# SiLU computed whole on ScalarE, and another order of the first loads, in a two-layer hybrid decoder

**Profiler page.** The page is one execution under the profiler, slowest core; times in us unless marked ns, Lnnn a source line. Parts: engine busy times, 40 slices in busy tenths (PEclk is TensorE's granted clock), DMA queues, the critical chain, the costliest instruction groups (busy, mean ns, idle before and its releaser), DMA issues.

```text
span 2055.4 us, 39427 instructions
## 1 busy us (share of the span) xinstructions
PE 2006.7 (98%) x15891; PEld 1900.3 (92%) x15891; DVE 1295.2 (63%) x1889; ACT 832.3 (40%) x1211; POOL 226.5 (11%) x374
## 2 busy tenths in 40 slices
PE   7999999999999999999999999999999999999995
PEld 7999999999999999999999999999888888888884
DVE  5564546675555553344654476666788888888887
ACT  4412333443432322233222316434555555555554
POOL 0002431010000000000023411100200000000021
PEclk9999999999999999999999999999999999999998
DMA  5233348567322232322253385543876777777685
GB/s 185 80 104 118 117 155 279 167 184 278 107 93 93 92 93 87 99 83 93 63 167 103 101 288 184 179 134 124 288 269 233 272 261 263 249 269 270 234 313 187
DMA packets 110721, 357.54 MB, mean 174 GB/s; under 512 B 14760, under 2 KB 18928, under 8 KB 110328
## 3 DMA queue, kind: packets, MB, share of 16 engines
q1 hardware_dynamic: 88472, 282.13, 40.7%
q0 software_dynamic: 22128, 73.67, 10.7%
HBM read 309.91 MB, written 46.29 MB: 173 GB/s over the span
## 4 chain that ended last, share of the span: by engine, by line
PE 89%; DVE 5%; ACT 3%; issue 3%; DMA 1%; POOL 0%; ACTq 0%; SPq 0%; DVEq 0%; POOLq 0%
PE ps L1986 60%; PE ps L2322 10%; PE ps L1980 8%; PE ps L2336 4%; PE ps L2324 4%; ACT w_hi L851 2%; DVE w_lo L1238 2%; DVE gsum L1875 1%; DMA raw<-slabs 0%; PE ps L2245 0%; DVE usum L1885 0%; DMA second<-token_slots,order 0%; DVE h_lo L1247 0%; PE ps L2253 0%; DVE rs L1257 0%
## 5 line engine op out<-in xcount | busy, mean ns | idle before, releaser
L1238 DVE TENSOR_TENSOR w_lo<-raw,w_hi 128x1024 fp32r<-128x1024 f32 x320 | 395.8, 1237 | 264.8 <-ACT w_hi L851 262.3
L1986 PE MATMUL ps<-h_hi,w_hi 128*128 128x260 f32 x2544 | 524.5, 287 | 15.0 <-DVE h_lo L1247 13.9
L1986 PE MATMUL ps<-h_hi,w_lo 128*128 128x260 f32 x2544 | 513.1, 283 | 0.0
L1986 PE MATMUL ps<-h_lo,w_hi 128*128 128x260 f32 x2544 | 512.2, 283 | 0.0
L851 ACT ACTIVATE w_hi<-raw 128x1024 fp32r<-128x1024 f32 x320 | 335.0, 1052 | 385.2 <-PE ps L1986 374.5
L1986 PEld LDWEIGHTS ps<-h_hi,w_hi 128*128 128x128 f32 x2544 | 395.1, 189 | 20.2 <-DVE w_lo L1238 13.8
L1986 PEld LDWEIGHTS ps<-h_hi,w_lo 128*128 128x128 f32 x2544 | 392.7, 189 | 0.0
L1986 PEld LDWEIGHTS ps<-h_lo,w_hi 128*128 128x128 f32 x2544 | 392.3, 189 | 0.0
L2322 PE MATMUL ps<-hg,w_hi 128*128 128x320 f32 x1408 | 376.0, 350 | 6.4 <-DVE w_lo L1238 5.4
L2324 PE MATMUL ps<-hg,w_lo 128*128 128x160 f32 x1408 | 333.7, 237 | 0.0
L2322 PEld LDWEIGHTS ps<-hg,w_hi 128*128 128x128 f32 x1408 | 264.2, 188 | 40.2 <-DVE w_lo L1238 32.9
(11 more groups left out here) (383 smaller groups left out, 2551.9 us busy)
## 6 DMA issues: line engine op xcount, KB each, us to landing
raw<-slabs SPq DMA_DIRECT2D x321, 512.0 KB, 3.8
raw_more<-slabs SPq DMA_DIRECT2D x175, 512.0 KB, 4.5
gates_kept<-sq SPq DMA_DIRECT2D x64, 260.0 KB, 2.2
gs<-gates_kept POOLq DMA_DIRECT2D x64, 260.0 KB, 3.7
token_slots<-zeros POOLq DMA_DIRECT2D x1, 9600.0 KB, 35.0
Cs<-ml_C POOLq DMA_DIRECT2D x8, 512.0 KB, 7.2
kb<-mlstm_key_query_rows POOLq DMA_DIRECT2D x8, 512.0 KB, 7.9
qb<-mlstm_key_query_rows POOLq DMA_DIRECT2D x8, 512.0 KB, 9.2
```

Source lines behind the costliest of these rows:

```text
L1238: tt_op(w_lo[:, n % SPL], raw_slab(n), w_hi[:, n % SPL].bitcast(F32), ALU.subtract).then_inc(lo_ready, 1)
L1986: ins = mm(out[:, hf], wgt_part[:, slot, tile], in_part[:, kk, HALF * hf:HALF * (hf + 1)], start=first and not ends and in_part is in_hi, ...
```

**Timings so far.**

| | us |
|---|---|
| median of 3 runs (lowest, highest) | 2057.58 (2056.87, 2058.6) |
| the profiled execution | 2057.02 |
| its span | 2055.4 |
| TensorE busy | 2006.7 |
| VectorE busy | 1295.2 |
| ScalarE busy | 832.3 |
| GpSimd busy | 226.5 |

**Computes.**

```python
def swiglu(h, wg, wu, wd):
    return (jax.nn.silu(h @ wg) * (h @ wu)) @ wd
```

**Patch.** Four things change.

First, the function of `sig` and `msig` is Silu instead of Sigmoid. The multiplications L1673 and L1879 on VectorE go. In the feed-forward `rs` is multiplied with `sig`, and L1671 itself empties the pair; in the experts `msig` is multiplied with `usum`.

Second, SP loads slab 0 ahead of x, and x in three parts of 2, 3 and 3 blocks. Slab 0 is split in two halves with the first two blocks of x between them, and TensorE waits for the second half only at its fifth block.

Third, ScalarE runs a copy of one element as soon as the vectors have landed.

Fourth, `pool_keep` waits until slab 0 has been multiplied.

Besides, some semaphores are merged or go (`act_scaled`, `m_gate`, `tail_table`, and in the routing `first_weighed` and `first_found`).

```diff
-        for i in range(2):
-            half = slice(i * KT // 2, (i + 1) * KT // 2)
-            sp.dma_start(x[:, half], x_in[:, half]).then_inc(x_in_half[i], 16)
-            load(i)
+        load(0)
+        for i, part in enumerate((slice(0, 2), slice(2, 5), slice(5, KT))):
+            sp.dma_start(x[:, part], x_in[:, part]).then_inc(x_in_part[i], 16)
+        load(1)
...
+                pool.wait_ge(slab_done, 1)
                 pool.dma_start(pool_keep, pool_old).then_inc(st_keep, 16)
...
-                act.wait_ge(act_scaled, j * FF_TILES + (t + 1))
-                nc.scalar.activation(sig[:], af[:, t % 2], ACT.Sigmoid).then_inc(sig_ready, 1)
+                act.wait_ge(*evac(of + 2 * t, j))
+                nc.scalar.activation(sig[:], af[:, t % 2], ACT.Silu).then_inc(sig_ready, 1)
...
-            nc.scalar.activation(msig[:], gsum[:], ACT.Sigmoid).then_inc(m_sig, 1)
+            nc.scalar.activation(msig[:], gsum[:], ACT.Silu).then_inc(m_sig, 1)
...
-            act.wait_ge(m_gate, f0 + 1)
-            nc.scalar.activation(msig[0:1, 0:1], eps[0:1], ACT.Sigmoid).then_inc(table_loaded, 1)
+            act.wait_ge(m_act, f0 + 1)
+            nc.scalar.activation(msig[0:1, 0:1], eps[0:1], ACT.Silu).then_inc(table_loaded, 1)
...
-        split_hi(0)
-        for kk in range(KT):
-            gained_hi(0, kk, (x_in_half[kk // 4], 16))
+        nc.scalar.activation(rs[0:1, 1, 0:1], vec[0:1, 0, 0:1], ACT.Copy)
+        act.wait_ge(arrived[0], 16)
+        for half in range(2):
+            part = slice(4 * half, 4 * half + 4)
+            nc.scalar.activation(w_hi[:, 0, part], raw[:, 0, part], ACT.Copy).then_inc(
+                (first_half_hi, hi_ready)[half], 1)
+            gained_hi(0, half, (x_in_part[0], 16))
+        for kk in range(2, KT):
+            gained_hi(0, kk, (x_in_part[(kk + 1) // 3], 16))
...
-                tt_op(halves(af[:, t % 2]), out_ps(o), halves(rs[:, 0]), ALU.mult).then_inc(act_scaled, 1)
-                dve.wait_ge(act_scaled, f)
-                tt_op(rs[:, 1], af[:, t % 2], rs[:, 0], ALU.mult).then_inc(emptied[o % 2], 1)
+                tt_op(halves(af[:, t % 2]), out_ps(o), halves(rs[:, 0]), ALU.mult).then_inc(emptied[o % 2], 1)
                 split_lo(nf + 2 * t + 3, j)
-                dve.wait_ge(*evac(o, j))
                 dve.wait_ge(sig_ready, f)
-                tt_op(rs[:, 1], rs[:, 1], sig[:], ALU.mult).then_inc(gate_done, 1)
+                tt_op(rs[:, 1], sig[:], rs[:, 0], ALU.mult).then_inc(gate_done, 1)
...
-                dve.wait_ge(m_sig, f0 + (f + 1))
-                tt_op(ma[:, f % 2], gsum[:], msig[:], ALU.mult).then_inc(m_gate, 1)
...
-                tt_op(ma[:, f % 2], ma[:, f % 2], usum[:], ALU.mult).then_inc(m_act, 1)
+                dve.wait_ge(m_sig, f0 + (f + 1))
+                tt_op(ma[:, f % 2], msig[:], usum[:], ALU.mult).then_inc(m_act, 1)
```

More of the change, by code:

```diff
@@ L357, in decoder @@
     loaded = sem("loaded")
-    x_in_half = [sem("x_in_half0"), sem("x_in_half1")]
+    x_in_part = [sem(f"x_in_part{i}") for i in range(3)]
+    first_half_hi, first_half_lo = sem("first_half_hi"), sem("first_half_lo")
     arrived = [sem(f"arrived{i}") for i in range(RAW_ALL)]
@@ L372, in decoder @@
     small_copied = sem("small_copied")
-    act_scaled, gate_done = sem("act_scaled"), sem("gate_done")
+    gate_done = sem("gate_done")
     h_hi_ready, h_lo_ready = sem("h_hi_ready"), sem("h_lo_ready")
@@ L430, in decoder @@
     sqrt_table, root_ready, totals_ready = sem("sqrt_table"), sem("root_ready"), sem("totals_ready")
-    first_weighed, first_found, chosen_ready = sem("first_weighed"), sem("first_found"), sem("chosen_ready")
+    chosen_ready = sem("chosen_ready")
     first_gathered, first_hi, first_lo = sem("first_gathered"), sem("first_hi"), sem("first_lo")
@@ L436, in decoder @@
     hg_hi_ready, hg_lo_ready = sem("hg_hi_ready"), sem("hg_lo_ready")
-    m_sum, m_sig, m_gate, m_up, m_act = (sem(n) for n in ("m_sum", "m_sig", "m_gate", "m_up", "m_act"))
+    m_sum, m_sig, m_up, m_act = (sem(n) for n in ("m_sum", "m_sig", "m_up", "m_act"))
     table_loaded, lt_cleared = sem("table_loaded"), sem("lt_cleared")
@@ L442, in decoder @@
     rst_cleared = sem("rst_cleared")
-    y_main, tail_table = sem("y_main"), sem("tail_table")
+    y_main = sem("y_main")
     y_copied, y_stored, all_stored = sem("y_copied"), sem("y_stored"), sem("all_stored")
@@ L1225, in _ @@
                 other_tiles(last_act)
-                nc.scalar.activation(msig[0:1, 0:1], eps[0:1], ACT.Sqrt).then_inc(tail_table, 1)
+                nc.scalar.activation(msig[0:1, 0:1], eps[0:1], ACT.Sqrt)
         last_norm()
@@ L1750, in routing @@
             dve.wait_ge(root_ready, 1)
-            tt_op(first_root[:], sel_t[:, :, 0], rs_col[:], ALU.mult).then_inc(first_weighed, 1)
+            tt_op(first_root[:], sel_t[:, :, 0], rs_col[:], ALU.mult).then_inc(root_ready, 1)
             dve.wait_ge(x_turned, 4)
@@ L1756, in routing @@
             nc.vector.tensor_copy(first_at[:], ps[:, 4, 64:64 + 5 * E].rearrange(
-                "p (t e) -> p t e", e=E)[:, :, 0]).then_inc(first_found, 1)
-            dve.wait_ge(first_found, 1)
-            dve.wait_ge(first_weighed, 1)
+                "p (t e) -> p t e", e=E)[:, :, 0]).then_inc(root_ready, 1)
+            dve.wait_ge(root_ready, 3)
             for i in range(5):
@@ L1944, in _ @@
         dve.wait_ge(vectors_in, 16)
-        split_lo(0)
-        for kk in range(KT):
+        for half in range(2):
+            part = slice(4 * half, 4 * half + 4)
+            dve.wait_ge(*((first_half_hi, hi_ready)[half], 1))
+            tt_op(w_lo[:, 0, part], raw[:, 0, part], w_hi[:, 0, part].bitcast(F32),
+                  ALU.subtract).then_inc((first_half_lo, lo_ready)[half], 1)
+            gained_lo(0, half)
+        for kk in range(2, KT):
             gained_lo(0, kk)
@@ L1997, in slab_to_out @@
         def slab_to_out(n, o, in_hi, in_lo, ready=None, j=0, squares_at=None):
-            slab_ready(n, j)
+            if n:
+                slab_ready(n, j)
+            else:
+                pe.wait_ge(first_half_lo, 1)
             out_free(o, j)
             for kk in range(KT):
+                if n == 0 and kk == KT // 2:
+                    slab_ready(0)
                 if ready is not None:
```

**Predicted.** TensorE, busy 98% of the span, was taken to bound the kernel, so only its waits could be won. Start 4.6 plus feed-forward 0.6 gave 5.2 us off 2057.58, hence 2052.4 us, range 2050.0 to 2054.8.

**Effect.** Run time stayed within half a per cent, down by 0.27%.

The changed kernel takes 2052.52 us (median of 14 runs, 2050.84 to 2062.15), the kernel before 2056.94 beside it (14 runs, 2056.57 to 2067.35): a ratio of 0.9973, with a 95% interval of 0.9962 to 0.9985. So 4.4 us are gained, just over what a measurement can tell; 2052.4 was forecast. The profiled execution took 2051.37 us with a span of 2049.8, 5.6 us less than the span before. Some executions of most kernels here, before and after among them, are about 10 us longer; the profiles of silu_alone, pool_first, act_copies and hi_first_halved are of such executions and show a lower clock of TensorE from the routing on for some 24 us, and what is read from them lies outside that stretch.

The account below looks back on a forecast made before the run.

Parts of the forecast that it names:

- the whole list of what can be won: Whole kernel: the profile's listed waits of TensorE, including 13.9 us before the first matmul, hold everything that can be gained.
- The start's gain, 4.6 us: Start: glr is copied earlier, so slab 2 starts at 24.47 instead of 29.07 us; ends 3.5 and 5.7.
- 1.09 us for the pool copy's bytes at the rate of full queues: Start: without the pool copy in front, 448 KB less move at 420 GB/s, so x lands 1.09 us earlier.
- The table load: Start, ScalarE: its 1.28 us wait only for the vectors and are covered before slab 0; uncovered, up to 1.28 return.
- Halves of slab 0: Start: half of w_hi ends at 6.2 us, and TensorE starts at 8.5 with h_lo 0 and half of w_lo.
- What is won by then is kept: From 29.07 us to the feed-forward: only 0.5 us of waits, hanging on TensorE's own work, so the start's gain stays.
- Feed-forward, 0.6 us: First feed-forward tile: the PSUM pair is free one multiplication sooner, so TensorE's wait of 0.61 us goes.
- Experts, nothing: Expert tiles: removing 88 multiplications of 0.33 us gains 0, as VectorE then waits 1.35 us for w_hi.
- The activation's time: ScalarE: Silu takes as long as Sigmoid, 338 ns at 128x160 and 640 at 128x520; no difference counted.
- The rival that would have turned the sign: Experts: a longer new activation counts 80 times, deciding from 65 ns on; at 134 ns 2063.1 us; chance 5%.
- The late transfers: Start: rival that x still ends at 11.78 us, gaining only 3.5 + 0.6 = 4.1, 2053.5 us; chance 14%.
- the experts' gain: Experts: rival that VectorE's wait made w_lo late, so 5.4 + 4.1 us go too, 2042.9 us; chance 5%.

Follow-up runs that it names:

- silu_alone: The kernel before with Silu alone in place of Sigmoid and its multiplications, the old start kept: 2056.5 us, ratio 1.0003.
- pool_first: The changed kernel with the pool copy issued at once, as in the kernel before: 2053.14 us.
- act_copies: The changed kernel with the three copies out of PSUM at the end of the start (row_i, row_f, glr) made by ScalarE instead of VectorE: 2051.86 us.
- hi_first_halved: The changed kernel with w_hi made ahead of msig and msig made in two halves, in tiles 1 to 10 of each expert pass: 2040.43 us.
- hi_first: The changed kernel with ScalarE making w_hi of the next slab ahead of msig in tiles 1 to 10 of each expert pass: 2040.7 us.
- halved: The changed kernel with msig of tiles 1 to 10 made by two activations of 80 columns instead of one of 160: 2060.11 us.
- no_first_copy: The changed kernel without ScalarE's early copy of one element: 2052.33 us.
- slab0_whole: The changed kernel with slab 0 split by one instruction on each engine, not in halves: 2051.69 us.
- both_gk_first: The changed kernel with w_hi ahead of msig, ScalarE making the start's three last copies, and VectorE scaling gk before them: 2038.91 us.
- start_alone: The kernel before with the new start alone, feed-forward and experts keeping Sigmoid and the multiplications: 2052.47 us, ratio 0.9976.
- pool_later_alone: The kernel before with only the pool copy moved behind slab 0's last matmul: 2055.78 us, ratio 0.9999.
- hi_first_sigmoid: The kernel before with the new start and w_hi ahead of msig, Sigmoid and both multiplications kept: 2042.12 us, ratio 0.9921.

**Why the prediction came out, and which of its steps missed.**

**What bounds the kernel.** Right for this change: TensorE's list held all that it won, and 43.6 us of VectorE's work were worth next to nothing (silu_alone). But the step "the whole list of what can be won" missed: hi_first won 11.8 us where the list had 5.4 + 4.1 in the experts. The list leaves out short waits, so that places which it doesn't name can be as tight as those it does (halved).

**The start's gain, 4.6 us.** The mechanism held (two chains, VectorE's the later one, the copy of `glr` next), the size was low: slab 2 starts at 24.02 instead of 29.07, 5.05 us. What was mis-sized is the landings, that of the first part of x above all, with which the chain to `glr` begins:

| | predicted | in the profile after |
|---|---|---|
| slab 0 landed | 5.6 | 5.21 |
| first part of x landed | 6.9 | 6.50 |
| x complete | 10.7 | 10.4 |
| first matmul | 8.5 | 8.19 |
| `w_lo` of slab 1 | 13.73 | 13.29 |
| wait for `glr` | 1.1 | 1.27 |
| slab 2 | 24.47 | 24.02 |

The term behind them, 1.09 us for the pool copy's bytes at the rate of full queues, was no constant: the copy is worth 0.87 in the old order and 2.0 in the new. By the fit for GpSimd's path in the Trainium skill, page "DMA: Bandwidth & Descriptors", section "Anatomy of one DMA — SWDGE (gpsimd) path", slab 0's 512 KB would have taken an estimated 3.2 us; issued at 1.45 on SP's queue, they were in use 3.76 later, at 5.21, so the trace doesn't agree here either.

**The table load.** The step "now hangs on the vectors" failed, though its cost of nothing was right: the load started at 0.97 and had ended 0.7 us before the vectors landed. With the early copy its instruction waits for nothing; without it (no_first_copy) it stands behind slab 0, and of the 1.28 us 0.71 come back, inside the bound given.

**Halves of slab 0.** The chain was worked out with them, as if they counted; slab0_whole shows no gain from them, since VectorE's work on its way to `glr` is the same.

**What is won by then is kept.** This is the step that missed in the median, though not in the profile. The profiled execution kept it all: 5.05 + 0.6, and 5.6 us of span; the fastest runs of the two kernels are 5.7 us apart as well (2056.57 and 2050.84). The medians differ by 4.4, since six of the changed kernel's 14 runs take 1.5 to 2.8 us more than the profiled one, and one 11. The prediction had named the longer wait for `glr` and counted it as time alone; slab0_whole shows that TensorE's clock can fall behind such a wait and cost 1.5 us more. That this is what happens in the changed kernel's longer runs is not shown. The tight times of act_copies, which has no wait for `glr`, speak for it. Against it as the only cause speak pool_first, which also spreads (2052.44 to 2054.82 without its longest) with a wait of only 0.78 in its profile, and the fall in hi_first and both_gk_first behind a wait of 0.9 that the kernel before has too. So the step is known and its cause open.

That the forecast met the median within 0.2 us is in part luck. It had a gain of 5.2 where the medians show 4.4, and it started from a median of 2057.58 out of three runs, where the kernel before took 2056.94 beside the changed one: the second error, 0.6, hides most of the first. The first error is itself made of two: the start won 0.45 more than forecast, and 1.2 of what the profile shows are missing from the medians.

**Feed-forward, 0.6 us.** Right: the wait is in the lists of all four kernels without Silu (before, start_alone, pool_later_alone, hi_first_sigmoid), and in none with it.

**Experts, nothing.** Right, for the reason given: the removed multiplication became part of one wait of 1.35 us for `w_hi`.

**The activation's time.** Right. The Trainium skill, page "ScalarE: Activation LUTs", section "Step-by-step: what each stage is for", has the same throughput for every function; with 338 and 638 ns for Silu the trace agrees. The rival that would have turned the sign was sized well: halved adds 0.10 us to each tile, which is over its point of 65 ns, and the kernel is indeed slower than before.

**The late transfers and the experts' gain.** Neither came. But the second wasn't far off: the 5.4 + 4.1 us that it spoke of hung on the very activation, and one order on ScalarE wins them, and 2.3 us more.

**What to carry to other kernels.**

Follow the path through the wait, not the work: VectorE's 29 us in the experts were worth nothing and ScalarE's order of two instructions 11.8, because the slab's high half stood behind an activation that nobody needed yet. Where a chain of short waits is suspected, lengthen one link a little; the count of places at which it is tight then comes out of the time, also of places that a list of waits leaves out. A wait left on TensorE can cost more than its length: the clock fell behind one for `glr` and behind two for `hg`, at 1.5 to 1.6 us each, and stayed up behind others as long. So a single profile may hold such a loss or not, and its granted clock is worth reading before two are compared.

**What the runs showed of the hardware.**

After standing still for 2.27 us, TensorE ran at the lower of its two levels (granted 0.50) for about 3.5 us, within a stage where it had been busy before and was busy afterwards (slab0_whole). It did the same behind a wait of 0.90 ahead of the first expert (hi_first, both_gk_first). Behind that same wait in the profiles of the changed kernel, start_alone and halved, and behind their waits of 1.27 to 1.80 for `glr`, it kept the full level. So the length of the wait alone doesn't decide it, and what does is open.

The same 448 KB of copy in DRAM delayed the loads of the start by 0.8 us (x in halves, slab 0 between them) or 2.0 (slab 0 first, x in three parts), by the landings of x. The second rests on more than one pair of profiles: with the copy later, the first part of x landed 4.5 to 4.9 us after its issue in ten kernels, and with the copy at once 6.6.
